# The second layer's feed-forward output product as seven products on token halves, with its weight sums on GpSimd

**Profile.** One profiled execution on the slowest core, in us unless ns is written; L12 is line 12 of the kernel. 1 busy time (PEld: TensorE's weight loads), 2 busy tenths in 40 slices (PEclk: granted clock), 3 DMA queues, 4 the chain that ended last, 5 costly groups with the idle time before them and its releaser, 6 DMA issues.

```text
span 1847.3 us, 24802 instructions
## 1 busy us (share of the span) xinstructions
PE 1650.9 (89%) x10578; PEld 1255.0 (68%) x10578; DVE 899.2 (49%) x1420; ACT 283.9 (15%) x619; POOL 500.5 (27%) x363
## 2 busy tenths in 40 slices
PE   6999999999999999999999999999999755674547
PEld 3888478888888868868888887778786312221223
DVE  3999668866672365683876544665223000000001
ACT  3000120000000221173011022351202000000000
POOL 2554146655632339001764222300000000000000
PEclk9999999999999999999999999999999877887779
DMA  9563435555441350025655980520097999999998
GB/s 398 189 228 125 137 124 173 182 182 165 163 180 63 129 214 1 1 92 207 249 209 215 367 353 1 200 81 26 2 391 304 424 430 432 428 432 429 434 430 347
DMA packets 44043, 421.95 MB, mean 228 GB/s; under 512 B 4912, under 2 KB 5312, under 8 KB 22944
## 3 DMA queue, kind: packets, MB, share of 16 engines
q1 hardware_dynamic: 24336, 345.26, 45.9%
q0 software_dynamic: 19168, 72.74, 11.3%
q10 hardware_dynamic: 432, 2.42, 0.4%
HBM read 419.35 MB, written 1.05 MB: 228 GB/s over the span
## 4 chain that ended last, share of the span: by engine, by line
PE 78%; DMA 16%; DVE 2%; issue 1%; ACT 1%; SPq 0%; POOL 0%; ACTq 0%; DVEq 0%; POOLq 0%
DMA ring<-w_gu 15%; PE PS L1347 14%; PE PS L1306 7%; PE PS L1426 7%; PE PS L1397 7%; PE PS L1495 6%; PE PS L1841 4%; PE PS L1891 4%; PE PS L1475 4%; PE PS L1511 3%; PE PS L1662 3%; PE PS L1619 2%; PE PS L1612 2%; PE PS L2170 1%; DMA ring<-w_ada 1%
## 5 line engine op out<-in xcount | busy, mean ns | idle before, releaser
L1644 PE MATMUL PS<-A,SC 128*32 128x512 f32 x448 | 62.8, 708 | 127.6 <-DMA A<-w_dn 121.0
L1347 PE MATMUL PS<-ring 128*128 128x256 f32 x672 | 148.5, 379 | 0.0
L1347 PEld LDWEIGHTS PS<-ring 128*128 128x128 f32 x672 | 127.7, 190 | 17.4
L1662 PE MATMUL PS<-ring,SC 128*32 128x512 f32 x768 | 99.1, 672 | 35.4 <-DMA ring<-w_gu 35.4
L1644 PEld LDWEIGHTS PS<-A,SC 128*32 128x32 f32 x448 | 15.5, 122 | 164.3 <-DMA A<-w_dn 127.3
L1347 PE MATMUL PS<-A,ring 128*128 128x256 f32 x504 | 112.2, 379 | 0.0
L2243 DVE CUSTOM_DVE_ANT_0 A<-A,SC,V 128x1024 f32<-128x1024 f32 x64 | 97.8, 1544 | 17.2 <-DMA A<-ada 17.2
L2243 DVE CUSTOM_DVE_ANT_0 ring<-ring,SC,V 128x1024 f32<-128x1024 f32 x64 | 104.9, 1660 | 2.0 <-DMA ring<-ada 2.0
L1347 PEld LDWEIGHTS PS<-A,ring 128*128 128x128 f32 x504 | 95.8, 190 | 13.4 <-issue 0.5
L1306 PE MATMUL PS<-A,ring 128*128 128x256 f32 x456 | 100.2, 379 | 0.0
L1662 PEld LDWEIGHTS PS<-ring,SC 128*32 128x32 f32 x768 | 25.2, 122 | 107.7 <-issue 65.9
(11 more groups left out here) (469 smaller groups left out, 3037.1 us busy)
## 6 DMA issues: line engine op xcount, KB each, us to landing
ring<-w_gu SPq DMA_DIRECT2D x24, 4096.0 KB, 36.1
A<-w_dn SPq DMA_DIRECT2D x31, 2048.0 KB, 30.8
ring<-ada POOLq DMA_DIRECT2D x64, 512.0 KB, 4.7
A<-ada POOLq DMA_DIRECT2D x64, 512.0 KB, 4.9
A<-w_gu SPq DMA_DIRECT2D x7, 4096.0 KB, 35.7
ring<-w_fin SPq DMA_DIRECT2D x22, 1024.0 KB, 5.4
ring<-w_fout SPq DMA_DIRECT2D x16, 1408.0 KB, 8.0
ring<-w_fin SPq DMA_DIRECT2D x11, 2048.0 KB, 8.5
```

The source lines that it names most:

```text
L1347: mm = pe.matmul(PS[:, bank, half * 256:half * 256 + 256], left[:, k], right[:, k], start=(k == 0), stop=(k == 3))
L1644: mm = pe.matmul(PS[CAP * e:CAP * (e + 1), 2 + half, :], HF[:, q * P + e * CAP:q * P + (e + 1) * CAP], down_slot(n, q, e * D + half * 512, ...
L1662: mm = pe.matmul(PS[CAP * e:CAP * (e + 1), g, :], XG[:, k * P + e * CAP:k * P + (e + 1) * CAP], gate_up_slot(k, w, w + 512), start=(k == 0 ...
```

**Timings so far.**

| | us |
|---|---|
| median of three runs | 1850.65 (1849.71 to 1850.78) |
| the profiled execution | 1849.05, span 1847.3 |
| TensorE busy | 1650.9 (89%) |
| VectorE busy | 899.2 (49%) |
| GpSimd busy | 500.5 (27%) |
| ScalarE busy | 283.9 (15%) |
| share of TensorE in the chain that ended last | 78% |

**Computes.**

```python
for i in range(DEPTH):                     # two layers in the first block, i = 0, 1
    mod = jax.nn.silu(c) @ w_ada[i] + b_ada[i]
    sh1, sc1, g1, sh2, sc2, g2 = jnp.split(mod[:, None, :], 6, axis=-1)
    ...
    x = x + g1 * y
    x = x + g2 * _swiglu(_modulate(_rms_norm(x, norm_ffn[i]), sh2, sc2), ffn_w_in[i], ffn_w_out[i])
...
mod = jax.nn.silu(c) @ ada_w[l] + ada_b[l] # second block, one layer: conditioning of the last layer
```

**Modification.**

1. `fout1` takes its 8 output tiles in 4 pairs and its tokens in two halves of 128. Each pair is seven block products of 11 matmuls, a 128 x 128 weight against 128 tokens.
2. For each pair GpSimd makes three weight sums of 128 x 1408 and VectorE one. VectorE also makes four sums of the hidden tiles before the first pair, and puts the outputs together with four additions and two updates of the residual for each pair. ScalarE copies the first product out of PSUM.
3. Of the last layer's conditioning groups, 0 to 3 move into `fout0` (one after pair 1, three after pair 2), 4 to 9 are in `fin1` (after steps 1, 3, 5, 6, 8, 9), and 10 and 11 stay in `fout1`.
4. The ring's plan lets the last `win` slots wait for the end of `fout1`, since weight sums lie there.

```diff
-        F1_GROUPS = {1: 0, 3: 1, 6: 2, 8: 3}
-        FOUT1_GROUPS = {m: m + 4 for m in range(KD)}
+        F1_GROUPS = {1: 4, 3: 5, 5: 6, 6: 7, 8: 8, 9: 9}
+        HID1 = HID[:, 0:KF * SEQ].rearrange("p (k s t) -> p k s t", k=KF, s=2)
...
 GpSimd, for pairs i = 0 to 3, with group loads between:
+            def fold_fout1(i):
...
+                slot_landed(pool, "fout1", 2 * i)
+                slot_landed(pool, "fout1", 2 * i + 1)
+                if i == 0:
+                    pool.wait_ge(sem("product"), MMB["fin1"] + 3 * 10)
+                elif i == 1:
+                    pool.wait_ge(sem("tr_att"), 2 * HEADS1 + 10)
+                else:
+                    pool.wait_ge(sem("product"), MMB["fout1"] + 4 * (i - 2) + 3)
+                pool.tensor_tensor(f[0], a21, a22, ALU.add).then_inc(sem("pool_made"), 1)
...
+                pool.tensor_tensor(f[1], f[0], a11, ALU.subtract).then_inc(sem("pool_made"), 1)
...
+                pool.tensor_tensor(f[3], a12, f[1], ALU.subtract).then_inc(sem("pool_made"), 1)
...
 TensorE:
-                for m in range(KD):
...
-                    for k in range(KF):
...
-                        mm = pe.matmul(PS[:, FOUT1_BANKS[m % 4], 0:SEQ], slot("fout1", m, k * 128, k * 128 + 128),
-                                       HID[:, k * SEQ:(k + 1) * SEQ], start=(k == 0), stop=(k == KF - 1))
+                def fold(bank, half, left, right, terms=range(11)):
+                    for k in terms:
+                        mm = pe.matmul(PS[:, bank, half * P:half * P + P], left[:, k], right[:, k],
+                                       start=(k == 0), stop=(k == 10))
+                    return mm
+
+                for i in range(4):
...
+                    fold(7, 2 * (i % 2), w0[:, 0:11], HID1[:, 0:11, 1, :]).then_inc(sem("product"), 1)
+                    if i == 0:
...
+                        fold(b + 1, 1, w0[:, 11:22], HID1[:, 11:22, 1, :], range(9))
+                        fin1_turned(10)
+                        pe.wait_ge(sem("pool_made"), FO1_POOL + 3)
+                        fold(b, 0, f[3], HID1[:, 11:22, 0, :], range(9))
+                        pe.wait_ge(sem("pt_att"), 2 * HEADS1 + 10)
...
+                    pe.wait_ge(sem("cv_sums"), 54 + i + 1)
+                    if i == 0:
+                        pe.wait_ge(sem("folded"), FO1_BASE - 2)
+                    fold(b + 1, 0, f[1], FO1T[1]).then_inc(sem("product"), 1)
+                    fold(b + 2, 0, f[0], FO1T[0])
...
+                    fold(b + 2, 1, f[2], FO1T[2]).then_inc(sem("product"), 1)
+                    slot_landed(pe, "fout1", 2 * i + 1)
...
+                    fold(last, half, w1[:, 11:22], FO1T[3]).then_inc(sem("product"), 1)
...
 VectorE:
+                dve.wait_ge(sem("pt_att"), 2 * HEADS1 + 9)
+                dve.tensor_tensor(FO1T[0], b12, b11, ALU.subtract).then_inc(sem("folded"), 1)
+                differences(0, 9, base + 1)
+                third(0)
+                dve.wait_ge(sem("pt_att"), 2 * HEADS1 + 10)
+                differences(9, 11, base + 1)
+                dve.wait_ge(sem("folded"), base + 4)
+                dve.tensor_tensor(FO1T[3], b21, FO1T[1], ALU.subtract).then_inc(sem("folded"), 1)
+                ada_ready(2, 10, (4,))
+                third(1)
...
+                for i in range(4):
...
+                    if i < 2:
+                        ada_group(2, 10 + i)
...                         (four additions, two updates of the residual)
+                    if i < 2:
+                        third(i + 2)
...
 VectorE, first layer's output product:
-                ada_ready(1, NG)
+                        ada_ready(1, NG)
+                    elif i < 3:
+                        ada_group(2, i - 1)
+                    if i == 2:
+                        ada_group(2, 2)
+                        ada_group(2, 3)
```

More of the change, by code:

```diff
@@ L59 @@
     ("fin1", 11, 4096, 4, 3),
-    ("fout1", 8, 2816, 4, 1),
+    ("fout1", 8, 2816, 4, 2),
     ("win", 6, 4096, 6, 4),
@@ L82 @@
 F1_BASE = 137 + 5 * 7
+FO1_BASE = F1_BASE + 4 + 5 * 10 + 6
+FO1_POOL = FOLDS + 2 + 3 * 10
+EARLY_G = 4
 CONV_S = ((10244, 10756, 11268, 18944), (20480, 20992, 21504, 22016))
@@ L124, in plan_stream @@
             owners.append((16384, 20480, len(plan) * 1000 + n - 1, name, n - 1))
+        if name == "fout1":
+            owners.append((12288, 19328, len(plan) * 1000 + n - 1, name, n - 1))
         if name == "qkv":
@@ L379, in build @@
         F1G = ST3[:, 0:2, :].rearrange("p b (s g t) -> p (b s) g t", s=2, g=2)
-        FOUT1_BANKS = (3, 4, 5, 2)
-        F1_GROUPS = {1: 0, 3: 1, 6: 2, 8: 3}
-        FOUT1_GROUPS = {m: m + 4 for m in range(KD)}
+        F1_GROUPS = {1: 4, 3: 5, 5: 6, 6: 7, 8: 8, 9: 9}
+        HID1 = HID[:, 0:KF * SEQ].rearrange("p (k s t) -> p k s t", k=KF, s=2)
+        FO1T = [o.rearrange("p (k t) -> p k t", k=11) for o in (ring[:, 17920:19328], A[:, 2048:3456])]
+        FO1T += [HID1[:, 0:11, 0, :], X[:, 2048:3456].rearrange("p (k t) -> p k t", k=11)]
+        FO1S = [[t[:, o + 1408 * i:o + 1408 * i + 1408].rearrange("p (k m) -> p k m", k=11) for i in range(4)]
+                for t, o in ((ring, 12288), (A, 9728))]
         FIRST_KV = X[:, 3072:3328]
@@ L517, in _ @@
                     if name in ("qkv", "win") and i == 5:
-                        groups = PG_BASE[2 if name == "qkv" else 3]
+                        groups = PG_BASE[2] + EARLY_G if name == "qkv" else PG_BASE[3]
                         sp.wait_ge(sem("ada_step"), ada_steps(groups))
@@ L683, in _ @@
                 fold_out(i, True)
+                group_loads(PG_BASE[2] + i - 1)
+            group_loads(PG_BASE[2] + 3)
             pool.wait_ge(sem("res_done"), RB["aout"])
@@ L709, in _ @@
             pool.wait_ge(sem("exp_att"), 2 * HEADS1)
-            pool.wait_ge(sem("ada_step"), ada_steps(PG_BASE[2]))
             pool.wait_ge(sem("v_mm"), 21)
-            group_loads(PG_BASE[2])
+            group_loads(PG_BASE[2] + EARLY_G)
             def fold_fin1(j):
@@ L735, in _ @@
                     group_loads(PG_BASE[2] + F1_GROUPS[j - 2] + 1)
-            for g in range(max(F1_GROUPS.values()) + 2, NG):
-                group_loads(PG_BASE[2] + g)
-            pool.wait_ge(sem("product"), MMB["fout1"] + (8))
+            def fold_fout1(i):
+                w0 = slot("fout1", 2 * i, 0, 2816).rearrange("p (k m) -> p k m", k=KF)
+                w1 = slot("fout1", 2 * i + 1, 0, 2816).rearrange("p (k m) -> p k m", k=KF)
+                a11, a12, a21, a22 = w0[:, 0:11], w0[:, 11:22], w1[:, 0:11], w1[:, 11:22]
+                f = FO1S[i % 2]
+                n = FO1_POOL + 3 * i
+                slot_landed(pool, "fout1", 2 * i)
[7 more added lines that the diff above has]
+                pool.tensor_tensor(f[0], a21, a22, ALU.add).then_inc(sem("pool_made"), 1)
+                pool.wait_ge(sem("pool_made"), n + 1)
+                pool.tensor_tensor(f[1], f[0], a11, ALU.subtract).then_inc(sem("pool_made"), 1)
+                pool.wait_ge(sem("pool_made"), n + 2)
+                pool.tensor_tensor(f[3], a12, f[1], ALU.subtract).then_inc(sem("pool_made"), 1)
+            fold_fout1(0)
+            for i in range(1, 4):
+                if i < 3:
+                    group_loads(PG_BASE[2] + 9 + i)
+                fold_fout1(i)
+            pool.wait_ge(sem("product"), MMB["fout1"] + 16)
             pool.dma_start(DIST.rearrange("p c t -> p (c t)"), dist).then_inc(sem("dist_in"), 16)
@@ L1050, in _ @@
             ffn_in()
+            for i in range(4):
+                act.wait_ge(sem("product"), MMB["fout1"] + 4 * i + 1)
+                act.wait_ge(sem("folded"), FO1_BASE + 5 * (i - 1) + 1 if i else F1_BASE + 4 + 5 * 9 + 1)
+                act.activation(FIRST[:, 0:P], PS[:, 7, (i % 2) * 256:(i % 2) * 256 + P], ACT.Copy).then_inc(sem("ffn_act"), 1)
             act.wait_ge(sem("vecs_in"), 32)
@@ L1464, in ffn_out @@
             def ffn_out():
-                pe.wait_ge(sem("pt_att"), 2 * HEADS1 + 9)
-                for m in range(KD):
-                    slot_landed(pe, "fout1", m)
-                    if m >= 4:
-                        pe.wait_ge(sem("res_done"), RB["fout1"] + m - 3)
-                    for k in range(KF):
[L1471 to L1474, removed]
-                        mm = pe.matmul(PS[:, FOUT1_BANKS[m % 4], 0:SEQ], slot("fout1", m, k * 128, k * 128 + 128),
-                                       HID[:, k * SEQ:(k + 1) * SEQ], start=(k == 0), stop=(k == KF - 1))
-                    mm.then_inc(sem("product"), 1)
+                def fold(bank, half, left, right, terms=range(11)):
[3 more added lines that the diff above has]
+                    return mm
@@ new lines, in ffn_out @@
+                for i in range(4):
+                    w0 = slot("fout1", 2 * i, 0, 2816).rearrange("p (k m) -> p k m", k=KF)
+                    w1 = slot("fout1", 2 * i + 1, 0, 2816).rearrange("p (k m) -> p k m", k=KF)
+                    b = 3 - 3 * (i % 2)
+                    f = FO1S[i % 2]
```

(102 more changed lines are left out.)

**Outcome.** The kernel now needs 1.0% more time.

The changed kernel took 1870.47 us (median of 4 runs, 1869.73 to 1871.68) against 1850.7 us for the kernel before: a ratio of 1.0105, 95% interval 1.0093 to 1.0117. It is slower by 19.8 us.

What follows compares the result with a forecast made beforehand. TensorE was taken to set the time around the change, with VectorE, GpSimd and loads hidden under it. The terms summed as 1850.6 - 7.3 + 7 + 1 + 0.4 = 1851.7 us; forecast 1851 us, between 1843 and 1859.

Steps and rivals of the forecast that it cites:

- saving of 7.3 us on TensorE: Second layer's output product: 616 records of 128 columns at 0.112 us take 69.0 us, against 76.3 us for the plain product.
- stall at the start of the product: Start of the second layer's output product: VectorE's SBUF operations wait while the new GpSimd sums run, put at 7 us.
- 1 us in the input product: Two consecutive steps with a conditioning group each, twice, leave VectorE no slack before the transposes: 1 us.
- 0.4 us for the last additions: End of the second layer's output product: the last additions cost 0.4 us.
- nothing for the groups moved into the first layer: First layer's output product: the moved conditioning groups cost nothing, as TensorE has 33 us of work for each pair.
- The collision: VectorE operations on SBUF alone wait for GpSimd: 0.69 us of work took 2.83, each ending just after the GpSimd operation.
- undisturbed sum: Before the fourth product, VectorE's three hidden-sum operations and third weight sum take about 7.5 us, to 1015.3 us.
- the slow side: Second layer's output product: a pitch near 0.12 us with the same stalls gives 1857 us.

**Why the prediction was wrong.**

The prediction was 1851 us and no change that counts; the kernel took 1870.47 us, 1.05% more. Its terms were a saving of 7.3 us on TensorE, and costs of 7 us for a stall at the start of the product, 1 us in the input product, 0.4 us for the last additions and nothing for the groups moved into the first layer.

**The main cause** of the slower time is that VectorE's preparation of the second layer's output product runs beside GpSimd's weight sums, and a VectorE operation with two inputs in SBUF that starts while a GpSimd sum is running ends only after that sum. Three operations took 4.20, 4.30 and 4.56 us where they take 1.36, 1.35 and 1.62 us undisturbed, and TensorE stood still for 9.9 us. With one wait added, so that GpSimd starts its second set of sums after the preparation, the three ran undisturbed, the stall fell to 1.3 us and the kernel took 1859.24 us, 11.2 us less than the changed one. Operations that read one input from PSUM beside the same sums kept their 0.42 to 0.69 us. The Trainium skill says the same on its page "SBUF — State Buffer", section "Who interferes with whom": a VectorE instruction with two SBUF inputs contends with a GpSimd instruction that reads SBUF, and whoever comes second is blocked in full, not slowed in part. The trace agrees: the operation of 4.20 us ended 1.2 us after the sum that it met, near its undisturbed 1.36 us.

**The saving was sized right.** 88 records of 128 columns take 9.99 us, less 0.275 us of latency a pitch of 0.1117 us (9.715 / 87). The 616 records take 68.8 us at full clock, with 0.4 us of transposes 69.2; the plain product's stage took 76.5 us with the same transposes. That is 7.3 us less, as forecast.

**The step that failed in the product is the size of the stall, "7 us".** The collision was named, but its price was a guess added to an undisturbed sum. That sum was near: 7.5 us for the hidden sums and the weight sum (6.9 by its own rate of 0.69 us for 512 elements, over 5120 elements), and with the collision removed TensorE's next run began 6.2 us after the last hidden step. The trace has two waits, 4.6 and 9.9 us, 14.5 in all. The 4.6 us come from conditioning group 9, placed right behind a step with group 8: its second part waited 1.6 us for its load, the load of its third part landed only at 1010.1 us, as GpSimd's first sum began, and its last two parts took 4.19 and 4.17 us beside these sums. The last hidden step came 8.5 us after the start of the product in place of 3.0. At their undisturbed 1.28 us the two parts would have ended 5.8 us earlier, more than the wait: an estimate, so the same collision probably made this wait too. With group 9 taken out of that place as well, the wait was gone, though the kernel took 1858.22 us, hardly less, as the next operation then collided.

**Left out was the clock.** After the first wait the granted clock was 0.70 for 5 us and after the second 0.50 for 4.9 us (1.00 before; the two levels are 1.2 and 2.4 GHz): 22 records took 5.03 us in place of 2.62. The stage took 88.2 us; 68.8 for the records, 0.4 for the transposes and 14.5 of waits leave 4.5 us. Of these 3.8 are the clock, by the same runs of records at a clock of 1.00 in a later kernel, with GpSimd's second sums behind the preparation and three groups moved early in place of four (the transposes 1.11 us against 0.60, the 26 records behind them 4.07 against 3.17, the 22 behind the second wait 5.03 against 2.69). The other 0.7 are not: 0.6 are left over in that kernel too, with two waits and no lower clock. After the wait of 1.3 us, with the preparation undisturbed, the clock stayed at 1.00. The Trainium skill's page "TensorE: Matmul & The Clock Gate", section "What's actually happening", has the clock go down to 1.2 GHz when the engine is idle; the trace agrees with a granted clock of 0.50 behind the 9.9 us.

**The second step that failed is "the groups moved into the first layer's output product should cost nothing".** The argument was 33 us of TensorE work for each pair, which says how long VectorE may work there but not when its loads arrive. What counts is when the last of three groups after pair 2 is done. One part of it waited 7.1 us for a load of 512 KB, issued while the attention weights and the other groups' loads kept the DMA engines 95% busy; VectorE turned to the last pair 5.3 us after the last product had begun (643.55 - 638.21), and the next layer started 6.2 us later than before, part of it at a clock of 0.50. With the groups moved but the output product left plain, the kernel took 1855.27 us against 1851.2 (ratio 1.0021, 1.0008 to 1.0034), and the distance to the next product was 17.2 us; with three early groups it was 11.4 us, as in the kernel before, and the kernel took 1849.72 us, 8.5 us less than with four.

**The small terms:** the last additions, forecast at 0.4 us, cost 0.3. The input product, forecast at 1 us, cost 0.9, but that is partly luck. The 1 us was meant for two places where two consecutive steps have a group each. The first cost a wait of 0.7 us; the second is the one with group 9, and its wait of 4.6 us fell behind the input product's end.

The sum with the measured terms, all from the two profiled executions: -7.3 + 14.5 + 3.8 + 0.7 + 6.2 + 0.9 + 0.3 = 19.1 us, against 19.8 by the medians.

**The forecast of the slow side failed too.** The worst case named was 1857 us, from a slower pitch; the risk was in the waits, and a range that ends at 1859 us had no room for two of them and their clock.

What stays open: whether the product in this form could win. With all waits that were found removed but 5.0 us, it took 74.8 us against 76.5 and the kernel equalled the one before, 0.9994 (0.9984 to 1.0004). Removing the last collision, of GpSimd's sums of the first pair with the first hidden sum, was not tried.

**What to carry to other kernels.**

Before a change gives GpSimd work, list the VectorE operations with two SBUF inputs that TensorE waits for in that stretch, and price each at the length of the GpSimd operation beside it; one wait that puts GpSimd behind them was worth 11 us here. Work moved "into idle time" of an engine needs its own time of arrival: ask when its last load lands, and what that engine must do next. A product with fewer multiplications that replaces one without waits can give its saving back in waits for its preparation: of the 7.3 us here, 1.7 were left with 5.0 us of waits, and nothing with 14.5. A long stall also costs the clock behind it.

**What the runs showed of the hardware that was not expected.**

- In the second layer's output product the lower clock behind the waits cost about a quarter as much as the waits themselves: 3.8 us behind 14.5 us. A wait of 1.3 us cost none. Between these it went both ways: behind a wait of 2.94 us the same 22 records took 4.16 us in one kernel and 2.69 in another, and behind waits of 2.2 and 2.0 us the same 26 records took 4.80 and 3.17 us.
- GpSimd is slowed as well where it meets VectorE. In the first two pairs of the changed kernel the first 128x1408 sum of each took 3.16 and 3.20 us, the ones behind it, which began while VectorE was held, 4.02 to 4.14 us. With GpSimd's second sums put behind the preparation, VectorE once began first, by 0.07 us: its sum kept 1.63 us and GpSimd's took 4.58.
- A 512 KB load issued at 628.97 us landed 10.9 us later, against a median of 4.5 us for these loads in the whole kernel. In that time the DMA engines were 95% busy at 372 GB/s.
- GpSimd's queue ran in order for loads as for sums. With two groups after each of two pairs, a load that had to wait for its buffer held the sums behind it, and TensorE twice waited 11.4 us.
